# Experts' down projection turned around: activations stationary, 512-column weight rows moving, the last 32 slots in fp32 column groups

## The chip, the core and the metric

One core of one Trainium2 chip runs the whole program. The metric is the device time of one execution in microseconds (us), lower is better. Before the change it is 2060.65 us, the median of three runs (2058.47 to 2064.51).

## The reference, cut to what matters

A two-layer network takes 520 tokens (512 of a prompt, 8 single decode steps) of width 1024. Each layer has a mixer with four kinds of heads. Layer 0 ends with a dense feed-forward, layer 1 with a mixture of 8 experts of which each token uses two. The experts are what is changed:

```python
def _swiglu(h, wg, wu, wd):
    return (jax.nn.silu(h @ wg) * (h @ wu)) @ wd

def _moe(h, w_router, b_router, w_g, w_u, w_d):
    ...
    topv, topi = lax.top_k(probs, TOP_K)
    ...
    y = jnp.zeros(h.shape, jnp.float32)
    for e in range(N_EXPERTS):
        y = y + gates[..., e:e + 1] * _swiglu(h, w_g[e], w_u[e], w_d[e]).astype(jnp.float32)
    return y.astype(h.dtype)
```

Gate and up matrices are 1024 x 1408 per expert, the down matrix is 1408 x 1024. All is fp32. The kernel reaches that precision with fp32r products: each operand is split into a high part (rounded to fp32r) and a low part (the rest), and hi.hi + lo.hi + hi.lo is summed in PSUM.

## The kernel before

The five engines have a program each, written out by hand, and meet at semaphores. A *unit* is one weight block that SyncE loads, ScalarE (ACT) rounds to its high part, VectorE (DVE) subtracts to its low part, and TensorE (PE) multiplies. A unit of the gate or up matrix has 128 output columns of 1024 inputs (8 tiles of 128 x 128); a unit of the down matrix has 128 output columns of 1408 inputs (11 tiles). An expert has `EU` = 30 units: 22 alternating gate and up (f = 0 to 10, two each), then 8 down (m = 0 to 7).

**A turn** is one expert with `CAP` = 160 slots of tokens; here there are 8 turns, turn 0 and then a loop of 7 (`turn`, L1105 on PE, L1608 on ACT, L2348 on DVE). The tokens of an expert are gathered as rows of 4 KB by POOL (`fetch`, L596: two indirect DMAs of `ST_` = 80 rows), turned by PE into columns (`turned`, L1085), and split by ACT and DVE into `HG`. In gate and up units the weights are stationary and the 160 slots move: per 128 x 128 tile one product of 320 columns (high weights against high and low activations, side by side) and one of 160 (low weights against high activations), `narrow`, L1061:

```python
mm(PS[:, bank, 0:2 * CAP], whi[:, w], parts[:, j, :, :].rearrange("p w n -> p (w n)"), j == 0, False)
last = mm(PS[:, bank, 0:CAP], wlo[:, w], parts[:, j, 0, :], False, j == k - 1)
```

DVE adds the two halves of each bank (`both`, L2344), ACT applies silu, DVE multiplies, ACT and DVE split the result into `AG` (high and low). The down units go through `narrow` too, with `AG` moving: 11 tiles, 22 products a unit, and DVE adds the halves into `YT` (1024 features on partitions, 160 slots). In the next turn, after f = 1, PE turns `YT` back to rows with 16 transposes (`rows_out`, L1095), ACT scales the rows by their gate on the way out of PSUM (`rows_out`, L1599), and POOL stores them (`put`, L603, two DMAs). After the last turn each token's two rows are gathered (`collect`, L611) and added to the stream.

**What sets the order.** On each engine it is the order in the program. In f, DVE does: add gate halves, low part of unit 2f + 2, add up halves, multiply, low part of unit 2f + 3, low part of the activation (L2351 to L2363). ACT makes the high part three units ahead, once PE is done with the unit that held the buffer (`split_turn`, L1584); DVE makes the low part two units ahead (L2304). There are `SPLIT_E` = 3 split buffers and `RAW_E` = 6 raw buffers. At m = 2 of a turn PE, ACT and DVE do `turned` for the next expert. At f = 4 DVE does `select` for the next expert (L2316): five comparisons of the 160 slot numbers with the tokens' keys, one per token tile. At f = 6 PE does `key` (L1076). SyncE issues all weight loads in order, each after a wait for the buffer (`load_e`, L442); POOL issues fetches, stores and collects.

Of the kernel before, what the change touches and what calls it, by code (L numbers as in the profile page):

```python
# [26 lines left out]
P = 128  # L27
# [18 lines left out]
ST_ = CAP // 2  # L46
ZD = 16 * 16
HXD = ZD + 16 * NT
ZU, OU = 31, 8
# [4 lines left out]
EU = 2 * GF + KT  # L54
RAW, SPLIT = 3, 2
RAW_E, SPLIT_E = 6, 3
UNITS = [ZU + OW + 2 * EU, ZU + OW + EXPERTS * EU]
# [18 lines left out]
for _name, _w in (("ident", 128), ("neg", 128), ("tri", 128), ("lvl", 896), ("bones", 128), ("ones", 256),  # L76
                  ("irep", 64), ("sel", 512), ("ehp", 256), ("reset", 512),
                  ("rev", 8), ("eps", 1), ("ln8", 1), ("one", 1), ("tid", NT), ("caps", 4), ("slots", CAP), ("ecap", 8)):
    CON[_name] = (_n, _n + _w)
    _n += _w  # L80
# [3 lines left out]
def constants():  # L84
# [25 lines left out]
    put("slots", np.broadcast_to(np.arange(1, CAP + 1, dtype=np.float32)[None, :], (P, CAP)))  # L110
# [19 lines left out]
def build(nc, A, O):  # L130

    with ExitStack() as ctx:
# [8 lines left out]
        Whi3, Wlo3 = sb("w_hi3", [P, GF * P], F32R, more), sb("w_lo3", [P, GF * P], F32R, more)  # L141
        Wraw3 = sb("w_raw3", [P, RAW_E - RAW, GF * P], stack=more)
        SGG, AFG = sb("sgg", [P, 2, CAP], stack=more), sb("afg", [P, 2, CAP], stack=more)
        rest = sb("rest", [P, 2 * KT * TOK - (RAW_E - RAW + 2) * GF * P - 4 * CAP], stack=more)
# [20 lines left out]
        HG, AG = sb("hg", [P, KT, 2, CAP], F32R, experts), sb("ag", [P, GF, 2, CAP], F32R, experts)  # L165
        yt = sb("yt", [P, KT * CAP], stack=experts)
        YT = yt[:, :].rearrange("p (k t) -> p k t", k=KT)
        SelG = sb("sel_g", [P, NT, CAP], F32R, experts)
# [14 lines left out]
        YROW = xflat[:, 0:2 * D].rearrange("p (s d) -> p s d", s=2)  # L183
# [3 lines left out]
        YSD = nc.dram_tensor("rows_y", (EXPERTS * ROUNDS * 2, ST_, D), F32, kind="Internal").ap()  # L187
# [6 lines left out]
        def new(*names):  # L194
# [5 lines left out]
            "gtok_p", "gtok_v", "h_f", "h_hi", "h_lo", "hg_p", "hgh_a", "hgl_v", "hist_d", "hn_p", "hn_v", "hrs_a",  # L200
# [7 lines left out]
            "ssilu_a", "ssq_p", "st_v", "stail_a", "state_d", "stored", "stored_g", "sums_v", "tail_a", "tq_a",  # L208
            "tq_p", "tr_p", "turns_v", "unit_done", "up_p", "uw_p", "uw_v", "v_ord", "vn_v", "vp_a", "w_hi", "w_lo",
            "wo_add", "xm_a", "xt0_v", "xtr_p", "xtu_v", "xu_v", "y_p", "ys_a", "yt_v", "z_evac", "z_p", "zero_g", "zt_p")  # L210
# [141 lines left out]
        def raw_e(i):  # L352

            j = i % RAW_E
            return ((E0 + j) % RAW, Wraw[:, (E0 + j) % RAW, :]) if j < RAW else (j, Wraw3[:, j - RAW, :])

        def raw_loads(it, i):

            j = i % RAW_E
            return it * (EU // RAW_E) + (i // RAW_E + ((E0 + j) // RAW + 1 if j < RAW else 1))  # L360

        def split_e(i):

            j = i % SPLIT_E
            return (Whi[:, (E0 + j) % SPLIT, :], Wlo[:, (E0 + j) % SPLIT, :]) if j < SPLIT else (Whi3, Wlo3)
# [40 lines left out]
        def _(sp):  # L406
# [9 lines left out]
            for l in range(LAYERS):  # L416
# [24 lines left out]
                else:  # L441
                    def load_e(it, i, src):  # L442

                        if isinstance(it, int) and i < RAW_E:
                            if i < RAW:
                                sp.wait_ge(sem["w_lo"], E0 + i - RAW + 1)
                            elif i == RAW:
                                sp.wait_ge(sem["unit_done"], E0)
                        else:
                            sp.wait_ge(sem["w_lo"], it * EU + (E0 + i - RAW_E + 1))  # L450
                        place, dst = raw_e(i)
                        k = KT if i < 2 * GF else GF
                        sp.dma_start(dst[:, 0:k * P], src).then_inc(sem[f"w_raw{place}"], 16)

                    for i in range(EU):
                        load_e(0, i, A["wgu"][DENSE, i] if i < 2 * GF else A["wd"][DENSE, i - 2 * GF])
                    sp.wait_ge(sem["turns_v"], 1)
                    final = sp.value_load(NI[0:1, 0:1], min_val=EXPERTS - 1, max_val=EXPERTS * ROUNDS - 1)
                    with sp.Fori(1, final + 1) as it:
                        g = bass.ds(it % EXPERTS + DENSE, 1)  # L460
                        for i in range(EU):
                            src = A["wgu"][g, i, :, :] if i < 2 * GF else A["wd"][g, i - 2 * GF, :, :]
                            load_e(it, i, src.rearrange("g p n -> (g p) n"))
# [12 lines left out]
        def _(pool):  # L476
# [20 lines left out]
            def state_in(l, dst, name):  # L497

                pool.dma_start(dst, A[name][l]).then_inc(sem["state_d"], 16)
# [10 lines left out]
            for l in range(LAYERS):  # L510
# [20 lines left out]
                for j in range(6):  # L531
                    pool.dma_start(CB[:, j, T + KCH - 1:CW - 1].rearrange("p (b w) -> p b w", w=KCH)[:, :, 0:KCH - 1],
                                   A["gconv"][l, j]).then_inc(sem["hist_d"], 16)
# [3 lines left out]
                for j in range(2):  # L537
                    pool.dma_start(w3[:, j, :, 0:KSC - 1], A["sconv"][l, j]).then_inc(sem["hist_d"], 16)
# [30 lines left out]
                pool.wait_ge(sem["state_d"], l * 80 + 64)  # L569
                pool.dma_start(YCL.rearrange("p j w -> p (j w)"), YCD[l]).then_inc(sem["state_d"], 16)  # L570
# [25 lines left out]
            def fetch(it, before):  # L596
# [3 lines left out]
                for s in range(2):  # L600
                    pool.indirect_dma_start(HROW[0:ST_, s, :], None, HX[:, :], bass.IndirectOffsetOnAxis(ap=IDX[0:ST_, s:s + 1], axis=0)).then_inc(sem["hrow_d"], 16)

            def put(it, before):  # L603
# [12 lines left out]
            pool.wait_ge(sem["turns_v"], 1)  # L616
# [8 lines left out]
            pool.wait_ge(sem["ys_d"], final * 32 + HXD)  # L625
# [3 lines left out]
            pool.wait_ge(sem["ys_d"], final * 32 + (HXD + 32))  # L629
# [4 lines left out]
        def _(pe):  # L634
# [426 lines left out]
            def narrow(i, bank, k, parts, last_tile=None):  # L1061

                whi, wlo = split_e(i)
                for j in range(k):
                    if last_tile is not None and j == k - 1:
                        pe.wait_ge(sem["sglu_v"], last_tile)  # L1070
# [5 lines left out]
            def key(it):  # L1076

                pe.wait_ge(sem["selg_v"], it + 1)
                for s in range(2):
                    for i in range(NT):  # L1080
                        last = mm(PS[0:ST_, 6, 4 * s:4 * s + 4], SelG[0:TT, i, s * ST_:(s + 1) * ST_], GE[0:TT, i, :],
# [3 lines left out]
            def turned(it):  # L1085

                pe.wait_ge(sem["hrow_d"], it * 32 + 32)
                for k in range(KT):
                    for s in range(2):
                        a = (k % 3) * CAP + s * ST_  # L1090
                        last = pe.transpose(PS[:, k // 3, a:a + ST_], HROW[0:ST_, s, k * P:(k + 1) * P], ident[0:ST_, 0:ST_])  # L1091
# [3 lines left out]
            def rows_out(it):  # L1095

                pe.wait_ge(sem["yt_v"], it * KT + KT)
                pe.wait_ge(sem["gc_v"], it + 2)
                for s in range(2):
                    for m in range(KT):  # L1100
                        last = pe.transpose(PS[0:ST_, (6 if s == 0 else 4) + m // 4, (m % 4) * P:(m % 4) * P + P],  # L1101
                                            YT[:, m, s * ST_:(s + 1) * ST_], ident)
                    inc(last, "tr_p")

            def turn(it, before=None):  # L1105

                for f in range(GF):
# [5 lines left out]
                    for j in range(2):  # L1113
                        i = 2 * f + j
                        pe.wait_ge(sem["w_lo"], it * EU + (base + i + 1))
                        inc(narrow(i, 2 * j + f % 2, KT, HG), "unit_done")
                    if before is not None and f == 1:
                        rows_out(before)
                    if f == 6:
                        if before is not None:  # L1120
                            pe.wait_ge(sem["yrow_a"], before * 2 + 2)
                        key(it + 1)
                for m in range(KT):
                    if m == 2:
                        turned(it + 1)
                    pe.wait_ge(sem["w_lo"], it * EU + (base + 2 * GF + m + 1))
                    if m == 0:
                        pe.wait_ge(sem["gc_v"], it + 2)
                        pe.wait_ge(sem["sglu_v"], it * GF + (GF - 1))
                    elif m >= 2:  # L1130
                        pe.wait_ge(sem["yt_v"], it * KT + (m - 1))
                    inc(narrow(2 * GF + m, 4 + m % 2, GF, AG, it * GF + GF if m == 0 else None), "unit_done")
            pe.wait_ge(sem["turns_v"], 1)
# [6 lines left out]
            rows_out(final)  # L1140
# [14 lines left out]
        def _(act):  # L1155
# [121 lines left out]
            def gtail(l):  # L1277

                act.wait_ge(sem["hist_d"], 128 * (l + 1))
# [214 lines left out]
            def yhi(l, part):  # L1494
# [3 lines left out]
                elif part == 1:  # L1498
                    act.wait_ge(sem["state_d"], l * 80 + 80)
# [84 lines left out]
            def split_turn(it, i):  # L1584

                i += SPLIT_E
                n = (GF if 2 * GF <= i % EU else KT) * P
                place, raw = raw_e(i)
                act.wait_ge(sem[f"w_raw{place}"], 16 * raw_loads(it, i))
                act.wait_ge(sem["unit_done"], it * EU + (base + i - SPLIT_E + 1))  # L1590
                inc(act.activation(split_e(i)[0][:, 0:n], raw[:, 0:n], ACT.Copy), "w_hi")  # L1591
# [7 lines left out]
            def rows_out(it):  # L1599
                act.wait_ge(sem["ys_d"], it * 32 + HXD)  # L1600
                act.wait_ge(sem["slot_v"], it + 2)
                for s in range(2):
                    act.wait_ge(sem["tr_p"], it * 2 + (s + 1))
                    b = 6 if s == 0 else 4
                    ex(YROW[0:ST_, s, :].rearrange("p (a b) -> p a b", a=2), PS[0:ST_, b:b + 2, :], ACT.Copy, "yrow_a",
                       scale=GC[0:ST_, s:s + 1])

            def turn(it, before=None):  # L1608
                for f in range(GF):
# [5 lines left out]
                    ex(AG[:, f, 0, :], AFG[:, f % 2, :], ACT.Copy, "sahi_a")  # L1615
# [924 lines left out]
```

## Time and profile before

| | us |
|---|---|
| median of three runs | 2060.65 (2058.47 to 2064.51) |
| span of the profiled execution, from its first to its last instruction | 2063.6 |
| TensorE busy | 1864.9 (90%) |
| VectorE busy | 1182.2 (57%) |
| ScalarE busy | 874.2 (42%) |
| GpSimd busy | 186.2 (9%) |

The profile gives the profiled execution no time of its own besides the span. The experts' eight turns lie between 1390 and 2003 us of the span; the stages before them are not touched by the change apart from renamed semaphores. The busy share of TensorE overlaps the pipeline of its products, so it says little of how near its limit it is; the distance from one product to the next, in the timeline, does. Times below are us from the start of the span unless another unit stands there.

### The profile page before, as it was taken

The numbers are of one execution on the slowest core, as the hardware profiler recorded it, in microseconds if no ns is written. First come the engines' busy times: TensorE is split into PE (matmuls) and PEld (weight loads), VectorE is DVE, ScalarE is ACT, GpSimd is POOL, SyncE is SP. The second block draws the span as 40 slices with busy tenths as digits, with TensorE's granted clock in tenths as the row PEclk, the third lists the DMA queues.
The fourth block names the chain that finished last, engine by engine and source line by source line (L and its number), as shares of the span: only waits on it lengthen the run. The fifth ranks groups of instructions, "written<-read, shape, count | busy, mean of one in ns | idle before, by whom it ended". The sixth has DMA issues, their size and how long they took to land.

```text
span 2063.6 us, 35394 instructions
## 1 busy us (share of the span) xinstructions
PE 1864.9 (90%) x14277; PEld 1777.1 (86%) x14277; DVE 1182.2 (57%) x1755; ACT 874.2 (42%) x1305; POOL 186.2 (9%) x226
## 2 busy tenths in 40 slices
PE   4999999997999999969999888959999999999973
PEld 4988987786999999969898777949999999999973
DVE  3765444565333233256744446558788788888772
ACT  5642133544221222166221336335556556556542
POOL 2022200002000000010311001000000000000020
PEclk9999998799999999989999989969999999999995
DMA  4211021116732233222111211237778778678673
GB/s 150 85 52 42 21 74 56 37 60 258 309 104 91 83 93 102 84 47 84 42 42 31 74 56 38 75 105 223 241 249 259 227 246 275 215 247 273 215 211 83
DMA packets 74993, 271.20 MB, mean 131 GB/s; under 512 B 13728, under 2 KB 16176, under 8 KB 72832
## 3 DMA queue, kind: packets, MB, share of 16 engines
q1 hardware_dynamic: 63328, 219.77, 33.9%
q0 software_dynamic: 11552, 49.81, 7.3%
q8 instruction: 86, 1.41, 0.3%
q14 instruction: 27, 0.22, 0.0%
HBM read 234.22 MB, written 35.32 MB: 131 GB/s over the span
## 4 chain that ended last, share of the span: by engine, by line
PE 74%; DVE 14%; ACT 6%; issue 4%; DMA 2%; POOL 1%; DVEq 0%; POOLq 0%; SPq 0%; ACTq 0%
PE ps L636 72%; DVE sb_w_lo L2310 4%; DVE sb_s L1661 2%; ACT sb_s L1173 2%; DVE sb_s L1669 1%; DVE sb_afg L2346 1%; ACT sb_w_hi L1161 1%; DVE sb_h_lo L1661 1%; DVE sb_w_lo L1652 1%; ACT L1173 1%; DMA sb_w_raw<-in_wd 1%; PE ps L1101 1%; DMA sb_rows<-rows_y,sb_token_slot 0%; PE ps L1091 0%; ACT sb_gb L1173 0%
## 5 line engine op out<-in xcount | busy, mean ns | idle before, releaser
L636 PE MATMUL ps<-sb_h_hi,sb_w_hi 128*128 128x260 f32 x1952 | 574.8, 294 | 35.4 <-DVE sb_h_lo L1661 23.7
L636 PE MATMUL ps<-sb_h_hi,sb_w_lo 128*128 128x260 f32 x1952 | 561.8, 288 | 0.0
L636 PE MATMUL ps<-sb_h_lo,sb_w_hi 128*128 128x260 f32 x1952 | 561.8, 288 | 0.0
L636 PEld LDWEIGHTS ps<-sb_h_hi,sb_w_hi 128*128 128x128 f32 x1952 | 379.0, 194 | 49.4 <-issue 26.1
L636 PE MATMUL ps<-sb_hg,sb_w_hi 128*128 128x320 f32 x1408 | 378.3, 353 | 15.2 <-DVE sb_w_lo L2310 8.3
L1161 ACT ACTIVATE sb_w_hi<-sb_w_raw 128x1024 fp32r<-128x1024 f32 (+2 forms) x144 | 153.8, 1070 | 554.6 <-PE ps L636 554.5
L1591 ACT ACTIVATE sb_w_hi<-sb_w_raw 128x1024 fp32r<-128x1024 f32 (+1 forms) x241 | 276.0, 1146 | 252.6 <-PE ps L636 235.9
L636 PEld LDWEIGHTS ps<-sb_h_lo,sb_w_hi 128*128 128x128 f32 x1952 | 379.6, 194 | 1.5 <-issue 1.2
L636 PEld LDWEIGHTS ps<-sb_h_hi,sb_w_lo 128*128 128x128 f32 x1952 | 379.1, 194 | 0.0
L1652 DVE TENSOR_TENSOR sb_w_lo<-sb_w_raw,sb_w_hi 128x1024 fp32r<-128x1024 f32 (+2 forms) x144 | 181.4, 1260 | 327.2 <-ACT sb_w_hi L1161 327.1
L636 PE MATMUL ps<-sb_hg,sb_w_lo 128*128 128x160 f32 x1408 | 331.6, 236 | 0.0
L2310 DVE TENSOR_TENSOR sb_w_lo<-sb_w_raw,sb_w_hi 128x1024 fp32r<-128x1024 f32 (+1 forms) x240 | 317.5, 1323 | 0.0
L636 PEld LDWEIGHTS ps<-sb_hg,sb_w_hi 128*128 128x128 f32 x1408 | 265.5, 189 | 27.6 <-DVE sb_w_lo L2310 24.0
L636 PEld LDWEIGHTS ps<-sb_hg,sb_w_lo 128*128 128x128 f32 x1408 | 270.2, 192 | 0.0
L636 PE MATMUL ps<-sb_ag,sb_w_hi 128*128 128x320 f32 x704 | 187.9, 353 | 3.8 <-DVE sb_w_lo L2310 3.4
L636 PE MATMUL ps<-sb_ag,sb_w_lo 128*128 128x160 f32 x704 | 166.0, 236 | 0.0
L636 PE MATMUL ps<-sb_s 128*128 128x128 f32 (+2 forms) x1240 | 149.6, 277 | 10.9 <-DVE sb_s L1669 8.8
L636 PEld LDWEIGHTS ps<-sb_s 128*128 128x128 f32 (+1 forms) x1240 | 138.2, 186 | 17.2 <-DVE sb_s L1669 13.8
L636 PEld LDWEIGHTS ps<-sb_ag,sb_w_hi 128*128 128x128 f32 x704 | 133.0, 189 | 7.7 <-issue 4.7
L636 PEld LDWEIGHTS ps<-sb_ag,sb_w_lo 128*128 128x128 f32 x704 | 135.4, 192 | 0.0
L1173 ACT ACTIVATE sb_s<-ps 128x512 f32<-128x512 f32 (+7 forms) x126 | 60.7, 529 | 133.6 <-PE ps L636 130.4
L636 PE MATMUL ps<-sb_s,sb_con 128*128 128x260 f32 (+4 forms) x256 | 71.5, 438 | 47.4 <-DVE sb_s L1661 40.5
(267 smaller groups left out, 2357.6 us busy)
## 6 DMA issues: line engine op xcount, KB each, us to landing
sb_w_raw<-in_wgu SPq DMA_DIRECT2D x223, 512.0 KB, 4.1
sb_w_raw<-in_wd SPq DMA_DIRECT2D x80, 704.0 KB, 7.1
sb_w_raw<-in_wz SPq DMA_DIRECT2D x62, 512.0 KB, 3.6
rows_y<-sb_s POOLq DMA_DIRECT2D x16, 1280.0 KB, 30.5
sb_w_raw<-in_wo SPq DMA_DIRECT2D x16, 384.0 KB, 3.1
rows_y<-sb_x POOLq DMA_DIRECT2D x16, 320.0 KB, 5.5
sb_x<-in_xT SPq DMA_DIRECT2D x8, 260.0 KB, 5.2
rows_h<-sb_rows POOLq DMA_DIRECT2D x5, 416.0 KB, 4.9
```

Of the source, the lines that this page charges most:

```text
L636: return pe.matmul(out, lhsT, rhs, start=start, stop=stop, skip_group_check=True)
L1101: last = pe.transpose(PS[0:ST_, (6 if s == 0 else 4) + m // 4, (m % 4) * P:(m % 4) * P + P], YT[:, m, s * ST_:(s + 1) * ST_], ident)
L1161: inc(act.activation(Whi[:, s, 0:k * P], Wraw[:, raw, 0:k * P], ACT.Copy), "w_hi")
L1173: return inc(act.activation(out, in_, func, **kw), name)
L1591: inc(act.activation(split_e(i)[0][:, 0:n], raw[:, 0:n], ACT.Copy), "w_hi")
L1652: inc(dve.tensor_tensor(Wlo[:, s, 0:k * P], Wraw[:, raw, 0:k * P], Whi[:, s, 0:k * P].bitcast(F32), ALU.subtract), "w_lo")
L1661: return inc(dve.tensor_tensor(out, a, b, op), name)
L1669: return inc(dve.scalar_tensor_tensor(out=out, in0=a, scalar=s1, in1=b, op0=op, op1=op2), name)
L2310: inc(dve.tensor_tensor(lo[:, 0:n], raw_e(i)[1][:, 0:n], hi[:, 0:n].bitcast(F32), ALU.subtract), "w_lo")
L2346: inc(dve.tensor_reduce(out, PS[:, bank, 0:2 * CAP].rearrange("p (w n) -> p n w", w=2), AX.X, ALU.add), name)
```

## The change

The down matrix is now read by rows: a unit is 128 of the 1408 inputs with all 1024 output columns, so an expert has 11 down units (j = 0 to 10) and `EX` = 33 units in all. The first 128 slots (`BIG`) are stationary, as high and low parts in `AG`, and the weight rows move, 512 columns at a time, into PSUM banks 4 and 5. The last 32 slots (`SMALL`) stay in fp32: `AFG[:, j, 128:160]` is stationary and the raw fp32 weight rows move, in four groups of 256 columns, each into 32 partitions of its own of bank 6. All 11 units add into the same three banks, so the result has rows on partitions and no transposes are needed; ACT scales it straight from PSUM into `YROW` (128 rows) and `YROS` (32 x 4 rows), and `put` stores it with one DMA and four small ones. `AFG` now holds all 11 tiles, and the raw buffers number 11 (two of them in the space of `X`); a raw buffer of a down unit is free only when PE is done with the unit.

The loads of the down rows take, on each of 128 partitions, eight pieces of 512 B; before, a down unit was one piece of 5632 B per partition. `select` compares 256 slot numbers (the last 32 four times over) and `fetch` gathers 128 and 32 rows. `turned` stands at j = 4 on PE and j = 5 on ACT and DVE.

```diff
-ST_ = CAP // 2
+BIG, SMALL = P, CAP - P
+GRP = P // SMALL
+YB, YS_ = 512, D // GRP
+EX = 2 * GF + GF
-RAW_E, SPLIT_E = 6, 3
+RAW_E, SPLIT_E = 11, 3
+RAW_X = 2
+EW = KT * P
...
     def load_e(it, i, src):
...
-                            sp.wait_ge(sem["w_lo"], it * EU + (E0 + i - RAW_E + 1))
+                            sp.wait_ge(sem["unit_done" if i < RAW_E else "w_lo"], it * EX + (E0 + i - RAW_E + 1))
...
+                                src = A["wd"][g, :, :, rows_of(i)].rearrange("g m p c -> (g p) m c")
...
     def put(it, before):
-                for s in range(2):
-                    at = YSD[bass.ds(it * 2 + s, 1), :, :].rearrange("o p d -> (o p) d")
-                    pool.dma_start(at, YROW[0:ST_, s, :]).then_inc(sem["ys_d"], 16)
+                at = YSD[bass.ds(it, 1), :, :].rearrange("o p d -> (o p) d")
+                pool.dma_start(at[0:BIG, :], YROW).then_inc(sem["ys_d"], 16)
+                for g in range(GRP):
+                    pool.dma_start(at[BIG:CAP, g * YS_:(g + 1) * YS_], YROS[g * SMALL:(g + 1) * SMALL, :]).then_inc(sem["ys_d"], 16)
...
-            def rows_out(it):
-                pe.wait_ge(sem["yt_v"], it * KT + KT)
-                pe.wait_ge(sem["gc_v"], it + 2)
-                for s in range(2):
-                    for m in range(KT):
-                        last = pe.transpose(PS[0:ST_, (6 if s == 0 else 4) + m // 4, (m % 4) * P:(m % 4) * P + P],
-                                            YT[:, m, s * ST_:(s + 1) * ST_], ident)
-                    inc(last, "tr_p")
+            def down(i, j):
+                whi, wlo = split_e(i)
+                first, end = j == 0, j == GF - 1
+                hi, lo, rest, raw = AG[:, j, 0, :], AG[:, j, 1, :], AFG[:, j, BIG:CAP], raw_e(i)[1]
+                def big():
+                    for h in range(2):
+                        out, w = PS[:, 4 + h, 0:YB], slice(h * YB, (h + 1) * YB)
+                        mm(out, hi, whi[:, w], first, False)
+                        mm(out, lo, whi[:, w], False, False)
+                        last = mm(out, hi, wlo[:, w], False, end)
+                    return last
+                def small():
+                    for g in range(GRP):
+                        last = mm(PS[g * SMALL:(g + 1) * SMALL, 6, 0:YS_], rest, raw[:, g * YS_:(g + 1) * YS_], first, end)
+                    return last
+                parts = (big, small) if j % 2 == 0 else (small, big)
+                parts[0]()
+                return parts[1]()
...
-                for m in range(KT):
-                    if m == 2:
+                for j in range(GF):
+                    if j == 0 and before is not None:
+                        pe.wait_ge(sem["yrow_a"], before * 2 + 2)
+                    if j == 4:
+                        pe.wait_ge(sem["sglu_v"], it * GF + GF)
                         turned(it + 1)
-                    pe.wait_ge(sem["w_lo"], it * EU + (base + 2 * GF + m + 1))
...
+                    pe.wait_ge(sem["w_lo"], it * EX + (base + 2 * GF + j + 1))
+                    pe.wait_ge(sem["sglu_v"], it * GF + (j + 1))
+                    inc(down(2 * GF + j, j), "unit_done")
...
     ACT, rows_out:
-                for s in range(2):
-                    act.wait_ge(sem["tr_p"], it * 2 + (s + 1))
...
+                act.wait_ge(sem["unit_done"], it * EX + (base + EX))
+                ex(YROW.rearrange("p (a b) -> p a b", a=2), PS[:, 4:6, 0:YB], ACT.Copy, "yrow_a", scale=GC[:, 0:1])
+                ex(YROS, PS[:, 6, 0:YS_], ACT.Copy, "yrow_a", scale=GC[:, 1:2])
...
     DVE, turn:
-                for m in range(KT):
-                    if m == 2:
+                for j in range(GF):
+                    if j == 5:
                         turned(it + 1)
-                    dve.wait_ge(sem["unit_done"], it * EU + (base + 2 * GF + m + 1))
-                    both(YT[:, m, :], 4 + m % 2, "yt_v")
-                    split_turn(it, 2 * GF + m)
+                    split_turn(it, 2 * GF + j)
```

## Rows read from the trace of the kernel before

**Rows 1.** The page's chain that ended last, shares by engine.

```profile
PE 74%; DVE 14%; ACT 6%; issue 4%; DMA 2%; POOL 1%; DVEq 0%; POOLq 0%; SPq 0%; ACTq 0%
```

**Rows 2.** Chain of waits, 1385 to 2064: start, duration, what ran.

```profile
1524.44 1.11 PE ps L1091 x16
...
1547.83 1.23 DVE sb_w_lo L2310
...
1551.40 1.75 PE ps L1101 x16
...
1558.14 1.23 DVE sb_w_lo L2310
...
1567.06 0.61 DVE sb_w_lo L2310
...
1581.61 1.23 DVE sb_w_lo L2310
...
1627.23 1.75 PE ps L1101 x16
```

**Rows 3.** VectorE's timeline, 1515 to 1553: start, duration, operation, count, [idle before].

```profile
1518.35 0.49 DVE L2346 TENSOR_REDUCE sb_afg<-ps 128x160 f32<-128x320 f32 x1 [0.21 <-PE ps L636]
...
1519.20 1.62 DVE L2310 TENSOR_TENSOR sb_w_lo<-sb_w_raw,sb_w_hi 128x1408 fp32r<-128x1408 f32 x1
...
1529.09 0.48 DVE L2346 TENSOR_REDUCE sb_yt<-ps 128x160 f32<-128x320 f32 x1
...
1542.83 0.49 DVE L2346 TENSOR_REDUCE sb_yt<-ps 128x160 f32<-128x320 f32 x1 [1.21 <-PE ps L636]
```

**Rows 4.** ScalarE's timeline in the same stretch.

```profile
1525.76 2.38 ACT L1173 ACTIVATE sb_hg<-ps,sb_par 128x160 fp32r<-128x160 f32 x8
```

**Rows 5.** Groups by shape, 1385 to 2064: busy us, mean ns, idle before.

```profile
L2310 DVE TENSOR_TENSOR sb_w_lo<-sb_w_raw,sb_w_hi 128x1024 fp32r<-128x1024 f32 x176 | 214.0, 1216 | 0.0
...
L1591 ACT ACTIVATE sb_w_hi<-sb_w_raw 128x1024 fp32r<-128x1024 f32 x176 | 186.6, 1060 | 172.1 <-PE ps L636 172.0
...
L2321 DVE TENSOR_SCALAR sb_sel_g<-sb_con,sb_key_col 104x160 fp32r<-104x160 f32 x40 | 9.2, 300 | 0.3
```

**Rows 6.** TensorE's timeline in layer 0's output projection: the first and last of 19.

```profile
329.77 0.28 PE L636 MATMUL ps<-sb_h_hi,sb_w_lo 128*128 128x260 f32 x1
...
331.93 0.28 PE L636 MATMUL ps<-sb_h_hi,sb_w_lo 128*128 128x260 f32 x1
```

**Rows 7.** TensorE's timeline, fp32 products; 128*64 is rows by stationary columns.

```profile
345.99 0.44 PE L636 MATMUL ps<-sb_s 128*64 128x128 f32 x4
...
348.61 0.44 PE L636 MATMUL ps<-sb_s 128*64 128x128 f32 x4
...
349.42 0.28 PE L636 MATMUL ps<-sb_h_lo,sb_w_hi 128*128 128x260 f32 x1
...
441.40 0.61 PE L636 MATMUL ps<-sb_s 128*128 128x128 f32 x4
441.85 0.39 PE L636 MATMUL ps<-sb_ga,sb_s 128*128 128x128 f32 x2
...
1341.62 1.04 PE L636 MATMUL ps<-sb_x,sb_router_w 128*8 128x260 f32 x4
```

**Rows 8.** Hardware DMA queue: packets, MB, share of 16 engines; 440:460, 2044:2064, 1500:1651.6.

```profile
q1 hardware_dynamic: 1056, 1.05, 15.6%
...
q1 hardware_dynamic: 5200, 2.13, 39.7%
...
q1 hardware_dynamic: 8661, 34.69, 72.3%
```

**Rows 9.** End of the last turn: windows (engines, PEclk, DMA share, GB/s); the chain.

```profile
1990.00:1995.00 5.00, 5.00 (x29) 5.00 (x29) 2.14 (x3) 1.38 (x1) 0.00 (x0) 0.70 1.02 257
...
1989.60 13.15 PE ps L636 x88
...
2005.52 1.11 ACT sb_x L1173
```

More of the change, by code:

```diff
@@ L140, in build @@
         more = ExitStack()
[L141 to L144, printed above, removed]
+        Whi3, Wlo3 = sb("w_hi3", [P, EW], F32R, more), sb("w_lo3", [P, EW], F32R, more)
+        Wraw3 = sb("w_raw3", [P, RAW_H, EW], stack=more)
+        rest = sb("rest", [P, 2 * KT * TOK - (RAW_H + 2) * EW], stack=more)
         ctx.enter_context(more)
@@ L448, in load_e, with rows_of @@
                                 sp.wait_ge(sem["unit_done"], E0)
+                            elif i == RAW + RAW_H:
+                                sp.wait_ge(sem["rt_p"], 1)
+                                sp.wait_ge(sem["sq_a"], 4 * KT)
                         else:
-                            sp.wait_ge(sem["w_lo"], it * EU + (E0 + i - RAW_E + 1))
+                            sp.wait_ge(sem["unit_done" if i < RAW_E else "w_lo"], it * EX + (E0 + i - RAW_E + 1))
                         place, dst = raw_e(i)
[L452 to L457, printed above, removed]
+                        if i >= 2 * GF:
+                            dst = dst.rearrange("p (m c) -> p m c", m=KT)
+                        sp.dma_start(dst, src).then_inc(sem[f"w_raw{place}"], 16)
+                    def rows_of(i):
+                        return slice((i - 2 * GF) * P, (i - 2 * GF + 1) * P)
+                    for i in range(EX):
+                        load_e(0, i, A["wgu"][DENSE, i] if i < 2 * GF else
+                               A["wd"][DENSE, :, :, rows_of(i)].rearrange("m p c -> p m c"))
+                    sp.wait_ge(sem["sel_v"], 3)
                     final = sp.value_load(NI[0:1, 0:1], min_val=EXPERTS - 1, max_val=EXPERTS * ROUNDS - 1)
@@ L460, in _ @@
                         g = bass.ds(it % EXPERTS + DENSE, 1)
-                        for i in range(EU):
-                            src = A["wgu"][g, i, :, :] if i < 2 * GF else A["wd"][g, i - 2 * GF, :, :]
-                            load_e(it, i, src.rearrange("g p n -> (g p) n"))
+                        for i in range(EX):
+                            if i < 2 * GF:
+                                src = A["wgu"][g, i, :, :].rearrange("g p n -> (g p) n")
+                            else:
+                                src = A["wd"][g, :, :, rows_of(i)].rearrange("g m p c -> (g p) m c")
+                            load_e(it, i, src)
                     for i in range(SPLIT_E):
@@ L1059, in _, with narrow @@
             base = UB[1] + ZU + OW
-            def narrow(i, bank, k, parts, last_tile=None):
+            def narrow(i, bank, k, parts):
                 whi, wlo = split_e(i)
                 for j in range(k):
-                    if last_tile is not None and j == k - 1:
-                        pe.wait_ge(sem["sglu_v"], last_tile)
                     w = slice(j * P, (j + 1) * P)
@@ L1277, in gtail @@
             def gtail(l):
[L1279 removed]
+                act.wait_ge(sem["past_d"], l * PAST + HIST)
                 own(act, "z_evac")
@@ L1586, in split_turn @@
                 i += SPLIT_E
[L1587 removed]
                 place, raw = raw_e(i)
                 act.wait_ge(sem[f"w_raw{place}"], 16 * raw_loads(it, i))
[L1590 to L1591 removed]
+                act.wait_ge(sem["unit_done"], it * EX + (base + i - SPLIT_E + 1))
+                inc(act.activation(split_e(i)[0], raw, ACT.Copy), "w_hi")
             def turned(it):
@@ L2373, in turn @@
                         slots(it + 1)
-                for m in range(KT):
-                    if m == 2:
+                for j in range(GF):
+                    if j == 5:
                         turned(it + 1)
-                    dve.wait_ge(sem["unit_done"], it * EU + (base + 2 * GF + m + 1))
-                    both(YT[:, m, :], 4 + m % 2, "yt_v")
-                    split_turn(it, 2 * GF + m)
-            own(dve, "turns_v")
+                    split_turn(it, 2 * GF + j)
+            own(dve, "sel_v")
             own(dve, "v_ord")
```

123 lines of the change are left out of this document (58 added, 65 removed).

## The prediction

> **What bounds the kernel now.** I read the chain that ended last first: TensorE holds 74% of it and VectorE 14% [rows 1]. Then I followed the chain through a turn. One turn takes 75.83 us (from one block of row transposes to the next, 1551.40 to 1627.23 [rows 2]), and eight of them make up what the change touches. A turn has two halves, and VectorE's timeline gives the border: it starts to add the last up unit at 1518.35, when PE is done with it, and the last down unit at 1542.83 [rows 3]. So the down half takes 24.48 us and the gate-and-up half 51.35.
>
> In the gate-and-up half the reader should see a loop of two engines. The low parts on the chain stand 8.92 us apart over two f (1558.14 to 1567.06 [rows 2]), so f takes 4.46, though PE needs less. The loop is: the second unit of f ends, VectorE adds its halves and multiplies (0.85 us from the addition's start to the low part's, 1518.35 to 1519.20 [rows 3]), makes the low part (1.22 [rows 5]), and only then PE can run the unit that waits for it. The down half is different: there PE is the bound, with products of 320 and 160 columns. A gain in the down half counts in full only as long as ACT and VectorE keep up with shorter units.
>
> A change of 0.3%, about 6 us, is what a measurement of this kernel can tell from none. The sums are against the profiled execution, whose span is 2063.6; the page gives it no other time. That is 2.95 us (0.14%) over the median of the runs, 2060.65, and I apply the sum to the median.
>
> **The row transposes go.** They take 1.75 us on PE, but while they run VectorE catches up. From 1547.83 to 1558.14 two f with transposes take 10.31 us instead of 8.92 [rows 2], so they cost 1.39. That is saved in 7 turns: **-9.7 us**. ACT's part gets no longer and has slack at f = 2: nothing.
>
> **The selection grows.** Five comparisons on VectorE have 256 columns instead of 160. One of 160 takes 300 ns, and VectorE takes 1216 ns for 1024 columns [rows 5], 1.19 ns each, so 0.11 us more a piece, 0.57 a turn. It is on the path: the five f from 1558.14 to 1581.61 take 23.47 us where 22.30 are due [rows 2], so the selection and `key` already cost 1.17 there. Eight turns and one before them: **+5.1 us**. `key` loads 128 columns instead of 80; its ten tiny products I leave at their price.
>
> **The down half.** Let u be the time of one unit on PE.
> Six products of 512 columns: a product of 260 columns takes 0.120 us (18 steps in 2.16 us [rows 6]), that is 108 ns of columns at 2.4 GHz and 12 beside. So 512 columns take 213 to 225 ns; no row shows which. I take 0.22: 1.32 us a unit.
> Four fp32 products of 256 columns with 32 stationary columns: no row has this. An fp32 product of 128 columns over the full width takes 0.225 us (two in 441.40 to 441.85), so 256 columns take 0.45. Few stationary columns do not shorten it: with 8 of them, two products of 260 take 1.04 us [rows 7]. But where products go to two halves of the columns, 64 wide, 24 of them take 2.62 us, 0.109 each (345.99 to 348.61; each row is two products) [rows 7]: two run side by side, and each half streams data of its own. Four groups lie between 0.45 us (all four at once) and 1.96 (four of 0.49, one after the other). I take 0.45, since the halves lose nothing by running together.
> Change between full width and groups: after the 64-wide products end (348.61 + 0.44 = 349.05) the next full product but one starts at 349.42 where 349.17 + 0.12 is possible without loss, and one recorded product outlasts the distance to the next by 0.16 (0.28 against 0.12 [rows 6, 7]). The order big, small, small, big makes one change per unit: 0.17, between 0.1 and 0.3.
> So u = 1.32 + 0.45 + 0.17 = 1.94.
>
> Now the waits, with 0 at the end of the last up unit. Unit j = 1 needs a low part that starts at 0.85, takes 1.22, and reaches PE at 2.12: a wait, since PE has j = 0 done by about 1.75. A unit's recorded end lies 0.2 behind PE's. So j = 1 ends at 2.12 + 0.2 + 1.94 = 4.26, j = 3 at 8.14; `turned` takes 1.11 [rows 2], and j = 4 ends at 11.19. There ACT makes one high part (1.06 [rows 5], the next starts 1.0 later) and then splits the turned tokens; from its start at 1525.76 until VectorE is done with its share at 1529.09 it takes 3.33 [rows 3, 4]. Only then VectorE makes the low part of j = 7: ready 1.0 + 3.33 + 1.22 + 0.05 = 5.6 after j = 4. PE is done with j = 6 at about 3.7: **a new wait of 1.9 us**, with everything on PE's queue behind it. j = 10 ends 5.6 + 0.2 + 4 x 1.94 = 13.56 after j = 4, at 24.75. That is 0.27 more than the 24.48 of now, eight times: **+2.2 us**. What shorter units bring, the wait at j = 7 eats.
>
> **Transfers.** 1 KB pieces took 47 ns of an engine (15.6% of 16 x 20 us over 1056 packets), 416 B pieces 24 ns (39.7% over 5200) [rows 8]; in between, 512 B comes to 28. A down unit is 64 such packets per engine, 1.8 us, eleven of them 19.7 us, where now eight units of 5632 B pieces take about 14.1 on the same line. The queue is at 72.3% over two turns [rows 8], 54.8 us a turn; it would come to 60.4 of some 75. This stays under, so it costs nothing while the 11 buffers are ahead. SyncE's wait for the buffer of a down row now ends with the unit instead of its low part, some two units later, and all later loads queue behind it; eleven buffers instead of six cover that, and without them PE would wait up to two units. If 512 B reads from strided rows cost twice as much, it decides (rivals).
> In the last turn `collect` and the loads fill the queues (1.02 busy [rows 9]). Its down half should end at 1518.35 + 6 x 75.83 + 24.48 = 1997.8, and ends at 1989.60 + 13.15 = 2002.75 [rows 9]. With 11 raw buffers most down rows are there before `collect` starts: **-4.9 us**, at worst 0.
>
> **The end.** ACT's second scaling ends at 2006.63 (2005.52 + 1.11 [rows 9]), 3.9 us after PE's last product. Without transposes one piece of 1024 columns and one of 256 are done after about 1.6. POOL then issues five stores instead of two, which can take most of the 2.3 back: **-1.0 us**, 0 to -2.3. Inside the turns POOL's stores stand between f = 2 and the fetch at f = 7, five times 4.46 us later: nothing.
>
> Sum: -9.7 + 5.1 + 2.2 - 4.9 - 1.0 = -8.3, so 2052.3 us. This is **faster, just**: 0.4%.
>
> **Rivals.**
> *Two groups at a time.* An fp32 product is two records of its 128 columns, so the halves [rows 7] stream 48 x 128 columns in 2.62 us, 2.35 per ns: one per cycle of 2.4 GHz for both together, as an fp32r product does alone. If this is all that can be streamed, four groups take 2 x 0.44 = 0.87 us and u = 2.36. Then j = 1 waits for nothing, j = 4 ends at 12.91, j = 10 at 12.91 + 5.8 + 4 x 2.36 = 28.15: +3.67 a turn, +29.4, and the sum is +18.7: 2079. For it: no row shows more streamed; against it: the halves show no loss yet. It turns to slower from u = 2.2 on.
> *Groups of 0.55 us.* u = 2.04 gives 25.55 a turn, +8.6 in place of +2.2: 2058.7, no change. The Trainium skill, TensorE: Matmul & The Clock Gate, section "Measured speedup vs the span model", has three column tiles at 2.38 times one; an estimate by that ratio puts four near 0.55. No row here shows three or four groups.
> *The clock falls in the wait at j = 7.* After PE's wait of some 3 us in the last turn, 5 us ran at a granted 0.70 [rows 9], a loss of 1.5. Eight times: +12 on the sum, 2064, no change. Against it: the wait is 1.9.
> *Transfers bind.* At 56 ns a packet the turn needs 54.8 - 14.1 + 39.4 = 80 us of the queue, some 84 with POOL's: +8 a turn, about 2120.
> *No overlap at all.* Small takes 1.96, u = 3.45, the half 39.1: +14.6 a turn, about 2166. The halves speak against it.
> *The change does less than it says:* were the transposes hidden behind VectorE's loop altogether, the 9.7 fall out: 2062. The 10.31 against 8.92 speaks against it.
>
> **Chances.** The forecast 44%, two at a time 28%, groups of 0.55 us 12%, the clock 6%, transfers 4%, no overlap 3%, transposes hidden 3%. The forecast's own range is 2046 to 2059 (0.22 or 0.213 a product, the change 0.1 to 0.3, last turn and end). The range 2044 to 2084 adds two at a time with the same spread and leaves out transfers and no overlap. Faster by over 0.3%: 0.36 (most of the forecast); within 0.3%: 0.26; slower: 0.38. The likeliest single case is faster, but what lies behind it is mostly slower.
>
> **What would show it.** In the new profile four fp32 products of 32 stationary columns should start together and take about 0.45 us; 512-column products stand 0.22 apart. PE should wait for VectorE's low part once at j = 7, about 1.9 us, and for no load. f should still take 4.46 us, the down half 24.7, a turn 75.0. Four small products over 0.8 us, PE waiting for `in_wd` in turns 1 to 6, or a granted clock under 1.0 there would prove me wrong.

## The result and the profile after

The changed kernel takes 2086.73 us (median of four runs, 2079.85 to 2094.15), the kernel before 2060.27 beside it: 1.0119 times as long, 95% interval 1.0095 to 1.0144. The prediction was 2052.3 with a range up to 2084. It is slower, by 26.5 us, and misses the forecast by 34.4. The profiled execution took 2086.18 us, its span is 2084.4.

The page's totals and its chain that ended last, of the kernel after (the chain before: [rows 1]), and behind them the weight queue's line of the page before:

```profile
span 2084.4 us, 34970 instructions
PE 1872.7 (90%) x13973; PEld 1706.0 (82%) x13973; DVE 1156.4 (55%) x1715; ACT 869.5 (42%) x1329; POOL 202.9 (10%) x250
q1 hardware_dynamic: 145632, 219.77, 34.3%
...
PE 72%; DVE 16%; ACT 6%; issue 4%; DMA 1%; POOL 1%; DVEq 0%; POOLq 0%; ACTq 0%; SPq 0%
```

```profile
q1 hardware_dynamic: 63328, 219.77, 33.9%
```

The weight queue (packets, MB, share of 16 engines) has more than twice the packets it needed before at nearly the share it had, and TensorE is still on 72% of the chain. So nothing new has become the bound; some of TensorE's work got longer. The chain of waits through one turn shows which (start, duration, what ran; before: [rows 2]):

```profile
1604.69 0.50 DVE sb_rows L2366
...
1606.82 6.18 PE ps L660 x42
1613.01 3.33 PE ps L1109 x16
1616.34 2.19 PE ps L660 x14
...
1619.52 0.95 ACT sb_hg L1197 x3
...
1622.93 1.14 DVE sb_w_lo L2330
1624.11 12.46 PE ps L660 x88
...
1660.04 9.63 PE ps L660 x74
...
1691.44 3.33 PE ps L1109 x16
```

L1109 is `turned`: its sixteen transposes took 1.11 us before and now take 3.33 (3.54 once, where the clock falls, see below). From one to the next a turn takes 78.43 us (1613.01 to 1691.44); before 75.83, predicted 75.28. The stretch of 74 products, in which `key` stands, takes 9.63; before it took 9.21:

```profile
1571.52 9.21 PE ps L636 x74
```

TensorE's timeline around `turned` (start, duration, operation, count, [idle before <- releaser]):

```profile
1606.82 0.64 PE L660 MATMUL ps<-sb_w_raw,sb_rows 128*32 128x256 f32 x8 [0.18 <-DVE sb_w_lo L2330]
...
1612.85 3.49 PE L1109 MATMUL ps<-sb_con,sb_h_row 128*128 128x128 f32 x16
...
1624.11 0.64 PE L660 MATMUL ps<-sb_w_raw,sb_rows 128*32 128x256 f32 x8 [1.66 <-DVE sb_w_lo L2330]
```

The fp32 groups run as forecast: the eight records of one unit's four products start at 1624.11, and the next full-width product starts at 1624.68, 0.57 later, change of mode included. The wait for the low part at j = 7 is there, 1.66 us.

In three of the seven distances between `turned` and the next one 1.3 to 1.65 us more are lost (80.07, 79.74, 79.86 instead of 78.4). Windows of TensorE after two of these `turned` (window; length, busy time, count, granted clock, DMA share, GB/s):

```profile
1533.00:1537.00 4.00, 4.00 (x20) 1.00 0.75 247
1537.00:1541.00 4.00, 4.00 (x23) 0.57 0.02 9
...
1926.00:1930.00 4.00, 4.00 (x20) 0.94 0.77 235
1930.00:1934.00 4.00, 4.00 (x24) 0.63 0.12 48
```

Right behind `turned` (1533.27 to 1536.60 in the first) the granted clock is 0.57 on average over 4 us, so mostly at the lower of its two levels, 1.2 GHz. The third fall (1465:1469, 0.57) stands a few us later in its turn, behind the wait at j = 7. In the kernel before, the clock rises to 1.00 within the first 5 us of turn 0, as it does here, and then stays there until the last turn.

### The profile page after: what moved, and what is told of

It is laid out like the page before. It is cut to its first block, busy times and chain, and to the rows that moved or that the text cites. A ratio compares the mean times of both kernels' runs of the same rounds, so it can differ in the third digit from the quotient of the medians.

```text
span 2084.4 us, 34970 instructions
## 1 busy us (share of the span) xinstructions
PE 1872.7 (90%) x13973; PEld 1706.0 (82%) x13973; DVE 1156.4 (55%) x1715; ACT 869.5 (42%) x1329; POOL 202.9 (10%) x250
## 3 DMA queue, kind: packets, MB, share of 16 engines
q8 instruction: 85, 1.39, 0.3%
## 4 chain that ended last, share of the span: by engine, by line
PE 72%; DVE 16%; ACT 6%; issue 4%; DMA 1%; POOL 1%; DVEq 0%; POOLq 0%; ACTq 0%; SPq 0%
PE ps L660 69%; DVE sb_w_lo L2330 5%; DVE sb_s L1682 2%; ACT sb_s L1197 2%; DVE sb_rows L2366 2%; PE ps L1109 2%; DVE sb_s L1690 1%; ACT sb_w_hi L1185 1%; DVE sb_h_lo L1682 1%; DVE sb_w_lo L1673 1%; DVE sb_hg L1690 1%; ACT L1197 1%; DVE sb_sel_g L2341 0%; DMA sb_rows<-rows_y,sb_token_slot 0%; ACT sb_gb L1197 0%
## 5 line engine op out<-in xcount | busy, mean ns | idle before, releaser
L660 PE MATMUL ps<-sb_hg,sb_w_lo 128*128 128x160 f32 x1408 | 336.8, 239 | 0.0
L1614 ACT ACTIVATE sb_w_hi<-sb_w_raw 128x1024 fp32r<-128x1024 f32 x217 | 230.2, 1061 | 233.2 <-PE ps L660 229.9
L2330 DVE TENSOR_TENSOR sb_w_lo<-sb_w_raw,sb_w_hi 128x1024 fp32r<-128x1024 f32 x216 | 262.1, 1220 | 32.3 <-ACT sb_w_hi L1614 32.3
L660 PE MATMUL ps<-sb_w_hi,sb_ag 128*128 128x512 f32 x352 | 117.8, 417 | 0.0
L660 PE MATMUL ps<-sb_a_hi,sb_w_hi 128*128 128x260 f32 x352 | 99.9, 284 | 0.0
L660 PE MATMUL ps<-sb_a_hi,sb_w_lo 128*128 128x260 f32 x352 | 99.6, 283 | 0.0
L660 PE MATMUL ps<-sb_a_lo,sb_w_hi 128*128 128x260 f32 x352 | 99.4, 282 | 0.0
```

Source lines behind the costliest of these rows:

```text
L660: return pe.matmul(out, lhsT, rhs, start=start, stop=stop, skip_group_check=True)
L1614: inc(act.activation(split_e(i)[0], raw, ACT.Copy), "w_hi")
L2330: inc(dve.tensor_tensor(lo, raw_e(i)[1], hi.bitcast(F32), ALU.subtract), "w_lo")
```

## The experiments

Three theories. **T1:** the transposes alternate between 128 and 32 rows, and each change costs TensorE time. **T2:** a transpose of 32 rows is dear wherever it stands. **T3:** the time is lost elsewhere, and a shorter `turned` would only be waited for later. T4, a rival inside T3, is that the 512 B pieces of the loads hold TensorE up.

**1. Grouped by size.** Six changes are left of sixteen.

```diff
-                for k in range(KT):
-                    for s, n in enumerate((BIG, SMALL)):
+                for ks in ((0, 1, 2), (3, 4, 5), (6, 7)):
+                    for s, n in enumerate((BIG, SMALL)):
+                        for k in ks:
...
```

> T1 (each change between transposes of 128 rows and of 32 rows costs TensorE time, and the 16 changes of `turned` are what was mis-sized): the same 16 transposes, grouped by size within each third, make 6 changes instead of 16. At (3.33 - 1.11) / 16 = 0.139 us a change `turned` falls from 3.33 to about 1.94 us and a turn from 78.4 to 77.0; the total from 2086.7 to 2069 to 2075, depending on whether the clock still falls behind it. T2 (a transpose of 32 rows is dear by itself, wherever it stands): `turned` stays at 3.3, the total at 2084 to 2090. T3 (the loss is elsewhere, `turned` only takes up time that would be waited later): `turned` may shorten, the wait at j = 7 grows by the same, the total stays within 3 us of 2086.7.

2071.84 us (2070.66 to 2074.56), ratio to before 1.0049 (1.0033 to 1.0065). Its chain of waits, one row of eight alike:

```profile
1607.68 2.00 PE ps L1110 x16
```

2.00 us where T1 said 1.94, and 15 us less in all. T2 and T3 fall: the transposes are the same sixteen, and the time comes out of the total. Ten changes less save 1.33 us, **0.133 us a change**; that leaves about 0.37 us for the eight small transposes themselves, with eight big ones at the 0.104 that run 5 shows. The single records say the same without a sum: here small ones in a row start 0.06 to 0.09 us after one another, big ones 0.11, while in the changed kernel a big one and a small one together take 0.43. Rows and columns change together in these transposes; which of the two counts, no run parts. Two clock falls are left, both behind the wait at j = 7 (a turn of 78.6 instead of 77.1).

**2. All rows, products for the small ones.** The 32 slots go over 128 rows (zeros below), as fp32 products with 32 columns of the identity.

```diff
...
+            dve.memset(HROW[:, 1, :], 0.0)
...
-                        last = pe.transpose(PS[:, k // 3, a:a + n], HROW[0:n, s, k * P:(k + 1) * P], ident[0:n, 0:n])
+                        rows = HROW[:, s, k * P:(k + 1) * P]
+                        last = (pe.transpose if s == 0 else mm)(PS[:, k // 3, a:a + n], rows, ident[:, 0:n])
```

> The 32 slots are turned by products over all 128 rows (rows 32 to 127 are zero) with the first 32 columns of the identity, so that nothing in `turned` changes the number of rows. T1: `turned` 1.1 to 1.9 us (eight transposes at about 0.07 and eight products of 32 columns whose price no row shows, 0.07 to 0.16), turn 76.2 to 77.0, granted clock 1.00 in the stretches after `turned`, total 2062 to 2072. T2: also shorter, since no transpose of 32 rows is left. T3: total within 3 us of 2086.7, as in the grouped kernel.

2074.13 us (2069.26 to 2077.65). `turned` takes 2.25 (1610.02 to 1612.27), more than the 1.9 that I allowed, and the total lies 2 us above the range: an fp32 product of 32 columns and a transpose beside it take 0.14 each. A poor replacement, so this run says little beyond that T3 is out. One clock fall is left, behind the wait at j = 7 of turn 0 (1465:1469, 0.57).

**3. The kernel before, with mixed transposes and nothing else.**

```diff
-                    for s in range(2):
-                        a = (k % 3) * CAP + s * ST_
-                        last = pe.transpose(PS[:, k // 3, a:a + ST_], HROW[0:ST_, s, k * P:(k + 1) * P], ident[0:ST_, 0:ST_])
+                    for s, n in enumerate((P, 32)):
+                        a = (k % 3) * CAP + s * P
+                        last = pe.transpose(PS[:, k // 3, a:a + n], HROW[0:n, s, k * P:(k + 1) * P], ident[0:n, 0:n])
...
+            dve.memset(HROW[:, 0, :], 0.0)
```

> The kernel before, with the sixteen transposes of 80 rows in `turned` replaced by eight of 128 and eight of 32 in turn (the moved slots hold the wrong tokens: slots 80 to 127 are zeros, slots 128 to 159 the tokens of 80 to 111; nothing else differs). T1 and T2: `turned` goes from 1.11 to about 3.3 us without anything else of the change, nine times 2.2 = +20 us, total 2078 to 2086. T3: `turned` may lengthen but the total stays within 5 us of 2060.

2091.63 us (2090.12 to 2096.64), 31 more than before and above the range, which held no change of the clock: these eight-and-eight transposes alone make the old kernel as slow as the new one, and slower. Its chain, and windows of TensorE behind it:

```profile
1603.54 3.38 PE ps L1091 x16
```

```profile
1603.00:1607.00 4.00, 4.00 (x22) 0.96 0.90 312
1607.00:1611.00 4.00, 4.00 (x17) 0.50 0.35 128
1611.00:1615.00 4.00, 4.00 (x23) 0.69 0.00 0
```

3.3 instead of 1.11, nine times, is the +20. The rest is clock: in five of the seven distances between `turned` and the next one the clock fell right behind `turned`, here to 0.50, for up to 8 us, and these are 1.5 to 3.1 us longer than the other two (79.5 to 81.1 against 78.0), 12 in all. A sixth fall stands behind the last `turned`.

**4. Down rows in 4 KB pieces.**

```diff
-                                src = A["wd"][g, :, :, rows_of(i)].rearrange("g m p c -> (g p) m c")
+                                src = A["wgu"][g, i - 2 * GF, :, :].rearrange("g p (m c) -> (g p) m c", m=KT)
```

> The 512 B pieces of the down rows are replaced by whole 4 KB pieces (taken from the gate and up matrix, so the numbers of the down projection are other ones; the work on the engines is the same). T1: loads are not what was lost, total 2080 to 2092, turn 78.4 to 80. Rival T4 (the many small packets hold up the queue and through it the low parts): total below 2078 and the turn below 77.5.

2084.42 us (2083.55 to 2085.29); a turn 78.39. That is the changed kernel's time (2079.85 to 2094.15). Over 1500:1651.6 the queue is at 70.3% with whole pieces and at 72.4% with the eightfold ones, so the small packets cost the queue little and TensorE nothing that shows. T4 falls. The clock falls three times here too, twice right behind `turned` and once behind the wait at j = 7.

**5. All sixteen over 128 rows and 128 columns.** The second tile's lower rows are zero, and two slots of 256 columns stand in each of banks 0 to 3, so that the surplus columns fall into unused space.

```diff
...
+            dve.memset(HROW[:, 1, :], 0.0)
...
-                        last = pe.transpose(PS[:, k // 3, a:a + n], HROW[0:n, s, k * P:(k + 1) * P], ident[0:n, 0:n])
-                    if k in (2, 5, 7):
+                        a = (k % 2) * 2 * P + s * P
+                        last = pe.transpose(PS[:, k // 2, a:a + P], HROW[:, s, k * P:(k + 1) * P], ident)
+                    if k % 2:
...
```

> All sixteen transposes of `turned` over 128 rows and 128 columns (rows 32 to 127 of the second gather's tile are zero, the surplus columns land in unused parts of banks 0 to 3); no change of rows and no fp32 product between them, unlike the kernel before this one. T1: `turned` 16 x 0.07 = 1.1 to 1.2 us as in the kernel before the change, a turn 78.4 - 2.2 = 76.2, total 2061 to 2068. If a transpose of 128 columns is dearer than one of 80 (0.14 rather than 0.07): `turned` 2.2, total as with one mode and products, about 2073.

2061.94 us (2056.84 to 2065.04), ratio to before 1.0005 (0.9993 to 1.0016): no difference left. Its chain, and the windows behind `turned`:

```profile
1603.92 1.75 PE ps L1109 x16
```

```profile
1604.00:1608.00 4.00, 4.00 (x39) 1.00 0.72 237
1608.00:1612.00 4.00, 3.59 (x24) 1.00 0.60 188
1612.00:1616.00 4.00, 3.04 (x19) 1.00 0.61 208
```

`turned` takes 1.75, steps of 0.104 to 0.109; the 1.1 of my expectation was for 80 columns, these are 128. More columns and more rows than the mixed form, and yet 1.6 us less: what costs is the change. A turn is 76.36, and the clock falls in no turn, though the wait at j = 7 is still there (1.38 to 1.44 us, a little shorter than the 1.66 of the changed kernel).

**6. The changed kernel, VectorE's share of `turned` one unit later.**

```diff
-                    if j == 5:
+                    if j == 6:
                         turned(it + 1)
```

> The changed kernel with only this: VectorE takes its share of `turned` one unit later than ScalarE (at j = 6), so it makes the low part of j = 7 first. If the wait at j = 7 is a true part of the turn: it goes (1.66 us, eight times), total 2071 to 2077, `turned` on TensorE stays at 3.33. Rival: VectorE's share is late for the low part of j = 8 instead, and the wait moves there: total over 2081. The clock: if its falls come from the wait at j = 7, none are left in the turns; if from the mixed transposes, they stay.

2074.49 us (2071.02 to 2077.63). Waits of TensorE, 1385 to 2064 (total us, times, longest), and a window behind `turned`:

```profile
PE ps L660 <- DVE sb_w_lo L2330: 10.2, 15, 1.2
```

```profile
1535.00:1539.00 4.00, 4.00 (x23) 0.58 0.02 7
```

The waits for the low part fall from 23.3 us (23 times) to 10.2, the total by 12: the wait was real and does not move on. Four clock falls stay, the last of them in the last turn, all in or right behind `turned`. So they don't need the wait; and run 5, with a wait of 1.4 us and without the alternation, has none. Whether 1.66 us without the alternation would have brought one, this pair does not say (runs 2 and 10 bear on it).

**7. Both.** Runs 5 and 6 together.

> All transposes over 128 rows, and VectorE's share one unit later. If the two costs are separate, they add: about 2064.5 - 13.3 = 2051 (2047 to 2056), a turn 74.5, granted clock 1.00 in all turns. If one only uncovers the other: 2058 to 2066.

2051.10 us (2047.22 to 2052.63), ratio to before 0.9957 (0.9941 to 0.9974): faster than both kernels. They add up, nearly: 10.8 less than run 5, where the order alone brought 12 on the changed kernel, whose wait was the longer one. A turn is 74.95, and the granted clock is 1.00 in every window of the turns.

**8. And the small selection.** VectorE compares 160 numbers; ScalarE copies the last 32 three times.

```diff
-                    dve.tensor_scalar(SelG[0:TT, i, :], cn("slots", slice(0, TT)), KC[0:TT, i:i + 1], None, ALU.is_equal)
+                    dve.tensor_scalar(SelG[0:TT, i, 0:CAP], cn("slots", slice(0, TT))[:, 0:CAP], KC[0:TT, i:i + 1], None, ALU.is_equal)
...
```

> As the one before, and VectorE compares 160 slot numbers again; ScalarE makes the three copies of the last 32. If the selection's growth stands on the path as predicted (0.6 us, nine times): 5 us less than the kernel without this, about 2046 (2041 to 2052). If it is hidden, or ScalarE's copy takes its place: no difference within 2 us.

2049.49 us (2048.57 to 2051.04), ratio 0.9949 (0.9932 to 0.9965). The intervals of this and the last overlap, so the total does not tell them apart; the turn does, 74.68 against 74.95. I expected 0.6 a turn and got 0.27. The group of comparisons (busy us, mean ns), first here, then in the kernel without this:

```profile
L2349 DVE TENSOR_SCALAR sb_sel_g<-sb_con,sb_key_col 104x160 fp32r<-104x160 f32 x40 | 9.2, 299 | 0.3
```

```profile
L2341 DVE TENSOR_SCALAR sb_sel_g<-sb_con,sb_key_col 104x256 fp32r<-104x256 f32 x40 | 11.2, 349 | 0.3
```

50 ns a comparison, five a turn: 0.25. They do stand on the path; they are cheaper than I had them.

**9. Two changes of mode in each unit.** On run 7's kernel.

```diff
-                parts = (big, small) if j % 2 == 0 else (small, big)
+                parts = (big, small)
```

> As the kernel with all transposes over 128 rows and VectorE's share one unit later (2051 us), but every down unit goes big, small, so that there are two changes between full width and column groups per unit instead of one. A unit is 1.98 us, of which six products at 0.229 and four groups in 0.455 leave 0.15. If this 0.15 is the change: a unit 2.13, a turn +1.5, total +12, about 2063 (2058 to 2068). If it belongs to the groups wherever they stand: no change, 2047 to 2054.

2062.23 us (2059.86 to 2063.84), 11 more. In TensorE's timeline a unit now takes 2.16 us, from one big part to the next:

```profile
1595.09 0.73 PE L660 MATMUL ps<-sb_w_hi,sb_ag 128*128 128x512 f32 x2 [0.18 <-DVE sb_w_lo L2330]
...
1596.68 0.64 PE L660 MATMUL ps<-sb_w_raw,sb_rows 128*32 128x256 f32 x8
1597.25 0.74 PE L660 MATMUL ps<-sb_w_hi,sb_ag 128*128 128x512 f32 x2
...
1599.41 0.74 PE L660 MATMUL ps<-sb_w_hi,sb_ag 128*128 128x512 f32 x2
```

2.16 against 1.98, so 0.18 for one change more, and a turn of 76.27 against 74.95. Ten more in a turn would be 1.8, and 1.3 is measured: the change behind j = 0 falls into the wait for the low part of j = 1, which both kernels have (2.33 us from the first product of j = 0 to that of j = 1 in both). Where the other 0.3 goes the runs do not show. The order that the change chose, with one per unit, is worth 11 us.

**10. The small parts left out.** On run 7's kernel.

```diff
-                parts = (big, small) if j % 2 == 0 else (small, big)
-                parts[0]()
-                return parts[1]()
+                if first:
+                    small()
+                return big()
...
```

> As the same kernel, but the last 32 slots are multiplied with the first down unit only and left out of the other ten (their rows are wrong, nothing else). If a small part costs what the trace shows (0.455 and 0.15 of a change) and the down half is bound by TensorE: ten units shorter by 0.6, 6 us a turn less, total 1999 to 2009. If ScalarE and VectorE become the bound of shorter units (1.06 and 1.22 in a row, two units ahead): only 2 to 4 us a turn, 2020 to 2035. If the groups ran in turn, two at a time (0.87): 8 us a turn or more, under 1990.

2017.34 us (2017.17, 2017.51), between two of the expected ranges. ScalarE starts a high part each time a unit ends:

```profile
1599.34 1.06 ACT L1614 ACTIVATE sb_w_hi<-sb_w_raw 128x1024 fp32r<-128x1024 f32 x1 [1.35 <-PE ps L660]
1600.72 1.06 ACT L1614 ACTIVATE sb_w_hi<-sb_w_raw 128x1024 fp32r<-128x1024 f32 x1 [0.31 <-PE ps L660]
1602.10 1.06 ACT L1614 ACTIVATE sb_w_hi<-sb_w_raw 128x1024 fp32r<-128x1024 f32 x1 [0.31 <-PE ps L660]
```

A unit without its small part takes 1.38, so the part with its change costs 0.60, as read from the trace. But a turn is only 4.4 us shorter, not 6: TensorE's waits for low parts rise from 10.5 to 24.2 us in all, 1.7 a turn. Both halves of the expectation are partly right. Twice the granted clock falls, in turn 0 behind a wait of 1.80 us for a low part (until 1454.90) and in the last turn behind one of 2.63 (until 1951.11), where ScalarE had waited for a down row still on its way:

```profile
1454.00:1458.00 4.00, 3.10 (x10) 0.80 0.85 286
1458.00:1462.00 4.00, 4.00 (x19) 0.78 0.67 226
...
1950.00:1954.00 4.00, 2.89 (x7) 0.66 0.79 317
```

All transposes are 128 wide here, so the clock can fall without the alternation, behind a wait. Behind six waits of 1.75 in the turns between it stays at 1.00.

## Why the prediction was wrong

**The step that failed** is "`turned` takes 1.11 [rows 2]". I took it as unchanged because it has the same sixteen instructions over the same tokens. But the change alters their shapes, 80 and 80 rows to 128 and 32, and the order alternates them: sixteen changes, which the trace of before prices at nothing, since there all have 80 rows. It should have been a term with bounds of its own. The runs put 0.133 us on each change (run 1), and run 3 shows the whole cost on the old kernel. The Trainium skill, TensorEngine Tiling (Array Packing), section Key Properties, has a rule that bears on this and that I left out: switching the tiling mode, as against the tile, drains TensorE. The runs agree that a change costs, 0.133 us among transposes and 0.18 between full width and groups (run 9); that a drain is what takes this time, no run shows by itself.

In the profiled execution 29.1 us were lost against the forecast (2084.4 against 2063.6 - 8.3). `turned` makes 8 x 2.22 = 17.8. The first product of turn 0 stands 1.8 later (1392.73, before 1390.92), of which 0.6 was forecast, so 1.2. The three falls make 4.4. The rest of a turn is 78.43 - 75.28 - 2.22 = 0.9 longer, 7.4 in eight. The end is 1.3 better than forecast (0.8 up to the second collect, 0.5 behind it). Sum 29.5, which is 0.4 too much. That run 5 still needs 2061.94, not 2052.3, fits: its turn is 1.08 over the forecast, 0.64 for its dearer `turned` (1.75) and 0.44 of that rest. The turn of 75.0 in the prediction's last paragraph is a slip: its own terms give 75.28.

The other steps, in their order:

- *Transposes gone, -1.39 a turn; selection, +0.57.* The down half from 1604.69 ends when ScalarE starts its next high part, at 1632.31: 27.62 us. So of 78.43 the gate-and-up half has 50.81, where 50.53 were due. Near right, but the selection by luck, since two errors cancel: the comparisons cost 0.25, not 0.57, 50 ns for 96 columns more where the low part's price gave 110; and `key`, whose products the prediction left "at their price", costs 0.42 more (9.63 against 9.21), with 128 columns loaded instead of 80. An f takes 4.48, not 4.46, which is another 0.2.
- *A unit, 1.94.* Measured 1.98: products of 512 columns stand 0.229 apart (taken 0.22, bound 0.225), the groups take 0.455, the change 0.15 to 0.18.
- *Four groups at once.* Right. Two at a time and no overlap fall on the 0.57 above. The 0.55 of the second rival is not seen: the four take 0.455, against the 0.45 that I worked out for one. That 0.55 was an estimate from the three tiles at 2.38 times one of the Trainium skill, TensorE: Matmul & The Clock Gate, section "Measured speedup vs the span model"; no run here has a single group to hold it against.
- *The new wait at j = 7, 1.9.* 1.66, and run 6 shows that it counts in full.
- *j = 4 ends at 11.19, j = 10 13.56 later.* By ScalarE's high parts (1618.56, 1632.31) 13.87 and 13.75; all but 0.65 of the miss is `turned`.
- *Transfers, nothing; last turn -4.9.* Right. No load is waited for and run 4 changes nothing; the queue is at 72.4%, 56.8 us of a turn, less than the 60.4 forecast. From `turned` to the end of its last product the last turn takes 19.42 us and a middle turn 19.40; before it was 23.46 against 18.52.
- *The end, -1.0.* From TensorE's last product to the second collect 8.9 us (2025.87 to 2034.73), before 10.7: -1.8. Behind it another 0.5 is gained.
- *The clock falls in the wait at j = 7, 6%.* Half right: it falls there in runs 1, 2, 4 and 10 and once in the changed kernel, but otherwise behind the alternation, without any wait too (run 6). With all transposes 128 wide and waits of at most 1.44 us at j = 7 (runs 5, 7, 8, 9) it falls nowhere in the turns; with waits of 1.8 and 2.6 (run 10) it falls twice. Why in some turns and not in others stays open.

## What to carry to other kernels

A step that keeps its count but changes its shapes is not an unchanged step: give it a term of its own, and look at what stands next to it. Keep one shape of tile for as long as you can on TensorE, pad rather than mix (1.75 us against 3.33 here), and order the work so that modes change seldom. And where one engine prepares data for another, a wait can be a matter of two lines in the wrong order: run 6 took 12 us off with one digit.

## What the runs showed of the hardware that was not expected

- A transpose of 32 rows between two of 128 costs 0.133 us a change, twice a transpose of 80 rows (0.069). Padding to 128 rows and columns is cheaper than mixing (run 5 against the changed kernel), and than grouping by size (2.00, run 1).
- Behind such a stretch the granted clock fell towards half for 4 to 8 us, six times in run 3, while TensorE was counted as busy throughout. It also fell behind some of the waits for a low part (1.67 us in run 1, 1.80 in run 10), and not behind others as long.
- Four fp32 column groups of 32 take together no longer than estimated for one, 0.455 us for 256 columns each.
- Pieces of 512 B cost the queue hardly more than 4 KB pieces for the same bytes: 72.4% against 70.3%.
